# A two-block layer on one core: first weights loaded ahead of the input, low parts ahead of the squares, modulation rows transposed and summed on VectorE

## The chip, the cores and the metric

The kernel runs on one core of a Trainium2 chip. The metric is the device time of one execution in microseconds: the median of three runs of the kernel before is 1922.47 us, from 1920.07 to 1923.03 us. The engines are named as the profile names them: PE (TensorE), DVE (VectorE), ACT (ScalarE), POOL (GpSimd), SP (the queue that issues most DMAs).

## The reference, cut to what matters

Two blocks work on x, 512 tokens of 1024 features, all in float32. The change lies at the start of the first block and in the preparation of the second:

```python
# first block, layer 0
h = rms_norm(x, mix_norm_g[0])            # x * rsqrt(mean(x*x) + EPS) * gain
z = h @ hg_w_in[0]                        # 13 column slots of 256; the first 6 are q and f
m = memory_attention(z[..., -MEM_W:], rms_norm(mem, mem_norm_g[layer]), w_mem_kv[layer], ...)
...                                       # gated recurrence, conv FFN, layer 1
# second block
mod_l = silu(c) @ w_ada + b_ada           # 1024 -> 3072: shift, scale, gate
mod_c = silu(c_ctx) @ w_ada + b_ada       # the same weights for the context vector
h_lat = rmsnorm(x, norm_g) * (1.0 + sc_l) + sh_l
```

So three things come together at the start: the norm of x, the first projections of its layer, and two rows of 3072 modulation numbers, which are needed much later but computed early.

## The kernel before, in words

**Weights.** All weight matrices are cut into slots of 128 x 2048 numbers, used in a fixed order (slot 0 is S_Z0, slots 6 to 9 are S_M, the key and value weights of the memory attention, slots 10 on are S_Z0B). Float32 accuracy comes from splitting: SP loads a slot into wraw (line 334, two buffers), ACT rounds it to a high part whi (`conv`, line 1211), POOL subtracts to get the low part wlo (`lo`, line 1095), and PE runs three matmuls per tile, high by high, high by low, low by high (lines 385, 403 to 405). Buffers alternate with the slot's parity. `conv(s)` waits until slot s-2 is used up (semaphore used), and the load of slot s until the low part of slot s-2 is done (lo_ready).

**Activations.** PE transposes x (line 477) in eight chunks; DVE copies a chunk out of PSUM (line 1724) into xT; ACT makes the high part hh with the norm's gain (`hi_x`, line 1225) and DVE the low part hl (`lo_x`, line 1719). ACT also squares each chunk (`squares`, line 1234), and DVE adds up the squares (`add_sq`, lines 1704 and 1706). `first_slot` (lines 403 to 405) uses chunk k as soon as its low part is there; `norm_sum` (lines 483 and 485) then sums the squares over the features, and the norm is applied to the results.

**Order.** Every engine's list is written out by hand, and each engine runs its list in order. What waits on one engine holds all that stands behind it there. PSUM is eight banks (`ps`): slots write banks 0 to 3, and a slot waits until DVE has emptied the slot two before it (emptied).

**Modulation.** `ada_slot` (line 465) multiplies twelve slots of w_ada with the two vectors, 32 partitions wide, in four partition groups; DVE copies the result to arow (line 1764): 12 tiles of 128 x 256, in which rows 32g and 32g+1 hold the two partial rows of group g. Before, a 0/1 matrix `sel` sums the four groups and transposes at once: 24 matmuls of two columns each (line 570), into PSUM; DVE adds the bias (line 1795) and prepares the scale (lines 1797 and 1799). Then come the projections of the memory (`mem_proj`, slots 6 and 7 for layer 0, 8 and 9 for layer 1). DVE empties these four slots into km and vm (lines 1805 and 1807), ACT squares km (line 1291), and PE sums these squares after slot 9 (line 603).

The four orders that meet around slots 6 to 9 are: on ACT, the high parts of the normed memory for layer 0 (eight, line 1221), conv(6), the same for layer 1 (eight), conv(7), conv(8), the square of km0 (which waits for emptied of slot 6), conv(9); on DVE the splits of the normed memory (lines 1787 and 1682), the modulation, then km and vm; on POOL the low parts of slots 6 to 9; on PE the code above.

Of the kernel before, what the change touches and what calls it, by code (L numbers as in the profile page):

```python
# [19 lines left out]
AX = mybir.AxisListType.X  # L20
# [43 lines left out]
for _name, _c in VEC:  # L64
# [4 lines left out]

CON = [("ones", 128), ("ident", 128), ("inv", 1), ("e1", 1), ("e64", 1), ("e192", 1), ("sel", 2), ("qks", 1), ("qke", 1), ("b64", 128), ("rot", 128), ("causal", 128), ("winmask", 128),  # L70
       ("lvl", 448)]
# [26 lines left out]
def build(nc, dr, out):  # L98
# [120 lines left out]
    with ExitStack() as ctx:  # L219
        def sem(name):  # L220
            return ctx.enter_context(nc.semaphore(name))
# [23 lines left out]
        cs_zero = sem("cs_zero")  # L245
        ada_used, ada_cs, ada_row, ada_t, mod_ready = (sem(n) for n in ("ada_used", "ada_cs", "ada_row", "ada_t", "mod_ready"))
        bm_ready, ctx_used = sem("bm_ready"), sem("ctx_used")
# [77 lines left out]
        def _(sp):  # L325
            def load_x(q):
                sp.dma_start(xtok[:, :, 256 * q:256 * q + 256],
                             dr["x"].rearrange("a (t p) d -> p (a t) d", p=P)[:, :, 256 * q:256 * q + 256]).then_inc(x_in[q], 16)
# [19 lines left out]

            load_x(0)
            load_x(1)  # L350
            load(0, dr["w0"][0])
            load_x(2)
            load_x(3)
            load(1, dr["w0"][1])
# [22 lines left out]
        def _(pe):  # L377
# [102 lines left out]
            def norm_sum(n):  # L480

                pe.wait_ge(sq_added, 8 * n + 7)
                mm(ps[:, 7, :], cc("ones"), sqacc, start=True, stop=False)
                pe.wait_ge(sq_ready, 8 * n + 8)
                mm(ps[:, 7, :], cc("ones"), tb[1], start=False, stop=True).then_inc(sum_ready, 1)
# [52 lines left out]

            first_slot(S_Z0, 0, nx_lo)
            norm_sum(0)  # L540
            pe.wait_ge(m_in, 16)
            for n in range(4):
# [4 lines left out]
                last.then_inc(tr, 1)  # L547
            pe.wait_ge(ada_cs, 1)
            for a in range(2):
                ada_slot(a)  # L550
            mid_slot(1)
# [13 lines left out]
            mid_slot(5)  # L565
            for tt in range(4):
                nc.tensor.transpose(ps[:, 5, 48 + tt:49 + tt], rstdn[0:1, tt * P:(tt + 1) * P], cc("ident")[0:1, 0:1])
            pe.wait_ge(ada_row, 6)
            for n in range(24):
                last = mm(ps[:, 5, 2 * n:2 * n + 2], arow[:, n // 2, n % 2 * P:n % 2 * P + P], cc("sel"), start=True, stop=True)  # L570
            last.then_inc(ada_t, 1)

# [17 lines left out]

            mem_proj(0)
            mem_proj(1)
            pe.wait_ge(mod_ready, 1)
# [594 lines left out]
        def _(act):  # L1188
# [58 lines left out]
            def x_chunk(k):  # L1247
                act.wait_ge(ev, k + 1)
                hi_x("mix0", k)
            squares(0, x_chunk, range(4))  # L1250
            conv_upto(0)
            act.dma_start(con[:, NC0:NC], dr["con"][:, NC0:NC]).then_inc(k_in, 16)
            act.dma_start(mtok[:], dr["mem"].rearrange("a (t p) d -> p (a t) d", p=P)).then_inc(m_in, 16)
            for a in range(3):
                load_ada(a)
            squares(0, x_chunk, range(4, 8))
            act.wait_ge(k_in, 16)
            conv_upto(1)
            rnorm(0, ps[:, 7, :], rstdn[:], 1.0 / D, cc("e1"))
            conv_upto(2)  # L1260
# [409 lines left out]
        def _(dve):  # L1670
# [51 lines left out]
            for n in range(8):  # L1722
                dve.wait_ge(tr, n + 1)
                V.tensor_copy(xT[:, n, :], ps[:, 4 + n % 2, :]).then_inc(ev, 1)
                if n >= 1:
                    lo_x(0, "mix0", n - 1)
                    add_sq(0, n - 1)
            lo_x(0, "mix0", 7)
            add_sq(0, 7)

# [30 lines left out]
            def ada_rows(r):  # L1761

                dve.wait_ge(ada_used, 2 * r + 2)
                V.tensor_copy(arow[:, 2 * r:2 * r + 2, :].rearrange("p a b -> p (a b)"), ps[:, 6 + r % 2, :]).then_inc(ada_row, 1)

            for n in range(4):
                dve.wait_ge(tr, 8 + n + 1)
                V.tensor_copy(memT[:, 2 * n:2 * n + 2, :].rearrange("p a b -> p (a b)"), ps[:, 4 + n % 2, :]).then_inc(ev, 1)
# [16 lines left out]
            for l in range(2):  # L1785
                for k in range(8):
                    split(lambda t: STT(out=t, in0=memT[:, k, :], scalar=vv(f"mem{l}", k), in1=msq[:, 2, :],
                                        op0=ALU.mult, op1=ALU.mult), mh[l][:, k, :], ml[l][:, k, :], wd=NMEM)
                flush()
                if l == 0:  # L1790
                    take_z0(5)

            dve.wait_ge(ada_t, 1)
            link(V.tensor_copy(rtok, ps[:, 5, 48:52]))
            link(TT(mod.rearrange("p (n c) -> p n c", c=2), ps[:, 5, 0:48].rearrange("p (n c) -> p n c", c=2),
                    vv("bada", 0, 24).unsqueeze(2).to_broadcast([P, 24, 2]), ALU.add))
# [593 lines left out]
def constants():  # L2390
# [15 lines left out]
    for l in range(7):  # L2406
        h = 64 >> l
        t = np.arange(64)
        c["lvl"][:, 64 * l:64 * l + 64] = i[:, None] // h == 2 * (t // h)[None, :]
    for g in range(4):  # L2410
        c["sel"][32 * g, 0] = c["sel"][32 * g + 1, 1] = 1
    c["qks"][:64], c["qks"][64:] = 1, 1 / 192
# [71 lines left out]
```

## Time and profile before

| what | value |
|---|---|
| median of three runs | 1922.47 us (1920.07 to 1923.03) |
| the profiled execution's own time | 1922.74 us |
| its span | 1920.7 us |
| PE busy | 1838.5 us, 96% of the span |
| DVE, ACT, POOL busy | 904.9, 729.9, 725.0 us |
| first matmul of slot 0 | 19.91 us after the span's start |
| first matmul after slot 9 (line 603) | 139.81 us |

The span is what the profile covers; the rest of the execution's time lies around it. The change touches the first 140 us. There the views to read are the timeline, which shows each engine's list in time with what ended an idle stretch, and the busy time by stretch, which has a column for PE's granted clock (1.00 is 2.4 GHz, 0.50 is 1.2 GHz).

### The profile page before, as it was taken

The numbers are of one execution on the slowest core, as the hardware profiler recorded it, in microseconds if no ns is written. First come the engines' busy times: TensorE is split into PE (matmuls) and PEld (weight loads), VectorE is DVE, ScalarE is ACT, GpSimd is POOL, SyncE is SP. The second block draws the span as 40 slices with busy tenths as digits, with TensorE's granted clock in tenths as the row PEclk, the third lists the DMA queues.
The fourth block names the chain that finished last, engine by engine and source line by source line (L and its number), as shares of the span: only waits on it lengthen the run. The fifth ranks groups of instructions, "written<-read, shape, count | busy, mean of one in ns | idle before, by whom it ended". The sixth has DMA issues, their size and how long they took to land.

```text
span 1920.7 us, 24551 instructions
## 1 busy us (share of the span) xinstructions
PE 1838.5 (96%) x9601; PEld 1492.1 (78%) x9601; DVE 904.9 (47%) x1280; ACT 729.9 (38%) x959; POOL 725.0 (38%) x226
## 2 busy tenths in 40 slices
PE   7999988999999999999999999998889999999998
PEld 5799766888888887667888888886777778878876
DVE  5235764565553116664465654005427725313552
ACT  4142133455554224553455555223124532221323
POOL 2253821343443443330343433443223334433321
PEclk9989999999999999999999999999999999999999
DMA  7632100323222232120223232223231122232221
GB/s 262 261 101 97 45 23 26 106 88 109 87 89 81 98 106 83 35 69 20 88 88 109 87 109 75 91 97 110 66 77 45 45 88 87 101 110 88 76 78 44
DMA packets 28663, 170.30 MB, mean 89 GB/s; under 512 B 2992, under 2 KB 5296, under 8 KB 12208
## 3 DMA queue, kind: packets, MB, share of 16 engines
q1 hardware_dynamic: 25200, 151.20, 23.1%
q10 hardware_dynamic: 3392, 18.09, 2.9%
q8 instruction: 52, 0.85, 0.2%
q14 instruction: 19, 0.16, 0.0%
HBM read 167.18 MB, written 2.10 MB: 88 GB/s over the span
## 4 chain that ended last, share of the span: by engine, by line
PE 67%; issue 17%; POOL 7%; DVE 6%; ACT 2%; DMA 0%; POOLq 0%; DVEq 0%; ACTq 0%
PE ps L385 40%; PE ps L764 12%; POOL wlo L1095 5%; POOL hk L1121 1%; DVE scr L2161 1%; PE ps L1016 1%; PE ps L1026 1%; PE ps L509 1%; PE ps L999 1%; PE ps L1027 1%; PE ps L1028 1%; PE ps L511 1%; PE ps L510 1%; PE ps L855 1%; PE ps L878 1%
## 5 line engine op out<-in xcount | busy, mean ns | idle before, releaser
L1095 POOL TENSOR_TENSOR wlo<-wraw,whi 128x2048 fp32r<-128x2048 f32 (+3 forms) x153 | 649.8, 4247 | 1073.9 <-ACT whi L1211 1056.0
L385 PE MATMUL ps<-hh,whi 128*128 128x512 f32 x1344 | 527.5, 392 | 2.3 <-DVE sig L2331 1.6
L385 PE MATMUL ps<-hh,wlo 128*128 128x512 f32 x1344 | 523.1, 389 | 0.0
L385 PE MATMUL ps<-hl,whi 128*128 128x512 f32 x1344 | 523.1, 389 | 0.0
L1211 ACT ACTIVATE whi<-wraw 128x2048 fp32r<-128x2048 f32 (+3 forms) x149 | 265.1, 1779 | 384.9 <-PE ps L385 308.1
L385 PEld LDWEIGHTS ps<-hh,whi 128*128 128x128 f32 x1344 | 252.3, 188 | 59.0 <-issue 3.6
L385 PEld LDWEIGHTS ps<-hl,whi 128*128 128x128 f32 x1344 | 252.4, 188 | 52.8 <-issue 1.2
L385 PEld LDWEIGHTS ps<-hh,wlo 128*128 128x128 f32 x1344 | 252.3, 188 | 52.6
L1997 DVE SCALAR_TENSOR_TENSOR scr<-ps,vec,scr 128x510 f32<-128x510 f32 (+1 forms) x176 | 120.2, 745 | 93.1 <-ACT scr L1413 93.1
L764 PE MATMUL ps<-gh,whi 128*128 128x512 f32 x352 | 137.1, 389 | 1.3 <-DVE gl L2012 1.3
L764 PE MATMUL ps<-gl,whi 128*128 128x512 f32 x352 | 136.9, 389 | 0.0
L764 PE MATMUL ps<-gh,wlo 128*128 128x512 f32 x352 | 136.9, 389 | 0.0
L2024 DVE TENSOR_TENSOR xT<-xT,ps 128x512 f32<-128x512 f32 x16 | 11.0, 688 | 205.1 <-PE ps L764 205.1
L764 PEld LDWEIGHTS ps<-gh,whi 128*128 128x128 f32 x352 | 66.1, 188 | 15.8 <-issue 2.1
L764 PEld LDWEIGHTS ps<-gh,wlo 128*128 128x128 f32 x352 | 66.1, 188 | 13.7
L764 PEld LDWEIGHTS ps<-gl,whi 128*128 128x128 f32 x352 | 66.1, 188 | 13.6
L2009 DVE TENSOR_TENSOR scr<-scr 128x512 f32<-128x512 f32 x44 | 67.2, 1527 | 4.6
L1993 DVE TENSOR_TENSOR ps<-ps,rstdn 128x512 f32<-128x512 f32 x44 | 30.8, 699 | 76.2 <-PE ps L385 56.2
L1413 ACT ACTIVATE scr<-ps,vec 128x512 f32<-128x512 f32 x88 | 62.8, 764 | 0.0
L1225 ACT ACTIVATE hh<-xT,vec 128x512 fp32r<-128x512 f32 x32 | 23.0, 718 | 94.4 <-DVE xT L2024 55.5
L1418 ACT ACTIVATE gh<-scr 128x512 f32 x44 | 27.8, 632 | 77.6 <-DVE scr L2009 77.6
L1211 ACT ACT_TABLE_LOAD x22 | 28.2, 1283 | 58.5 <-PE ps L385 58.5
(442 smaller groups left out, 2828.3 us busy)
## 6 DMA issues: line engine op xcount, KB each, us to landing
wraw<-in_w SPq DMA_DIRECT2D x63, 1024.0 KB, 4.9
wraw<-in_w0b SPq DMA_DIRECT2D x26, 1024.0 KB, 4.9
wraw<-in_w1o SPq DMA_DIRECT2D x26, 1024.0 KB, 4.9
wraw<-in_wd SPq DMA_DIRECT2D x32, 704.0 KB, 4.1
ada<-in_wada ACTq DMA_DIRECT2D x12, 1024.0 KB, 6.9
xtok<-in_x SPq DMA_DIRECT2D x4, 512.0 KB, 8.0
out<-ytok SPq DMA_DIRECT2D x2, 1024.0 KB, 4.2
wraw<-in_w SPq DMA_DIRECT2D x3, 576.0 KB, 3.9
```

The lines of the kernel that those rows point to most:

```text
L385: last = mm(o, l, r, start=(k == 0 and n == 0), stop=(k == K - 1 and n == 2))
L509: mm(o, w_(0, k), act(0, k), start=(j == 0), stop=False)
L510: mm(o, w_(0, k), act(1, k), start=False, stop=False)
L764: last = mm(ps[:, 4 + n, :], (whi, wlo)[a][:, par, k * P:(k + 1) * P], (gh, gl)[b][:, 11 * hf + k, :], start=(hf == 0 and k == 0 and m == ...
L1095: nc.gpsimd.tensor_tensor(wlo[:, s % 2, 0:wd], wraw[:, s % 2, 0:wd], whi[:, s % 2, 0:wd].bitcast(F32), ALU.subtract).then_inc(lo_ready, 1)
L1211: A(whi[:, s % 2, 0:wd], wraw[:, s % 2, 0:wd], ACT.Copy).then_inc(hi_ready, 1)
L1225: A(hh[:, k, :], xT[:, k, :], ACT.Copy, scale=vv(g, k)).then_inc(nx_hi, 1)
L1413: A(scr[:, 2 * u + ab, :], ps[:, 2 * par + ab, :], ACT.Identity, bias=vec[:, bass.ds(2 * i + col, 1)], scale=vec[:, bass.ds(2 * i + wc, 1) ...
L1418: A(gh[:].rearrange("p c t -> p (c t)")[:, bass.ds((2 * i + u) * T, T)], scr[:, 2 * u, :], ACT.Copy).then_inc(f_hi, 1)
L1993: TT(pa, pa, rstdn[:], ALU.mult).then_inc(f_sc, 1)
L1997: STT(out=dst[:, d:T], in0=src[:, 0:T - d], scalar=vec[:, bass.ds(2 * i + col, 1)], in1=dst[:, d:T], op0=ALU.mult, op1=ALU.add).then_inc(s ...
L2009: TT(a, a, b, ALU.mult).then_inc(f_g, 1)
```

## The change: what it does

1. SP issues the load of weight slot 0 ahead of the four loads of x. Before, it stood behind the first two.
2. On ACT, conv(0) stands ahead of the first chunk's high part, and the squares are taken out of the loop over chunks: all eight stand behind conv(1). On DVE the additions of the squares stand behind the last low part.
3. On PE the first two `ada_slot`s stand between slot 0 and `norm_sum`, in place of behind the memory's transposes.
4. The 24 two-column matmuls with `sel` become 24 transposes of 128 x 128, sixteen ahead of slot 6 (into banks 4 to 7) and eight behind slot 7 (banks 4 and 5). DVE sums the four partition groups with two reductions out of PSUM, one behind slot 5's emptying, one ahead of the bias. The four small transposes of rstdn (line 567 before) go with the second part. The constant `sel` is gone.

```diff
-            load_x(0)
-            load_x(1)
             load(0, dr["w0"][0])
-            load_x(2)
-            load_x(3)
+            for q in range(4):
+                load_x(q)
             load(1, dr["w0"][1])
...
             first_slot(S_Z0, 0, nx_lo)
+            pe.wait_ge(ada_cs, 1)
+            for a in range(2):
+                ada_slot(a)
             norm_sum(0)
...
             mid_slot(5)
-            for tt in range(4):
-                nc.tensor.transpose(ps[:, 5, 48 + tt:49 + tt], rstdn[0:1, tt * P:(tt + 1) * P], cc("ident")[0:1, 0:1])
+            def ada_transposes(n0, n):
+                for j in range(n0, n0 + n):
+                    b, c = 4 + (j - n0) // 4, (j - n0) % 4 * P
+                    last = nc.tensor.transpose(ps[:, b, c:c + P], arow[:, j // 2, j % 2 * P:j % 2 * P + P], cc("ident"))
+                last.then_inc(ada_t, 1)
+
             pe.wait_ge(ada_row, 6)
-            for n in range(24):
-                last = mm(ps[:, 5, 2 * n:2 * n + 2], arow[:, n // 2, n % 2 * P:n % 2 * P + P], cc("sel"), start=True, stop=True)
-            last.then_inc(ada_t, 1)
+            ada_transposes(0, 16)
...
             mem_proj(0)
+            pe.wait_ge(ada_sum, 1)
+            for tt in range(4):
+                nc.tensor.transpose(ps[:, 6, tt:tt + 1], rstdn[0:1, tt * P:(tt + 1) * P], cc("ident")[0:1, 0:1])
+            ada_transposes(16, 8)
             mem_proj(1)
...
-            squares(0, x_chunk, range(4))
             conv_upto(0)
+            for k in range(4):
+                x_chunk(k)
             act.dma_start(con[:, NC0:NC], dr["con"][:, NC0:NC]).then_inc(k_in, 16)
...
-            squares(0, x_chunk, range(4, 8))
+            for k in range(4, 8):
+                x_chunk(k)
             act.wait_ge(k_in, 16)
             conv_upto(1)
+            squares(0, lambda k: None)
             rnorm(0, ps[:, 7, :], rstdn[:], 1.0 / D, cc("e1"))
...
                     lo_x(0, "mix0", n - 1)
-                    add_sq(0, n - 1)
             lo_x(0, "mix0", 7)
-            add_sq(0, 7)
+            for n in range(8):
+                add_sq(0, n)
...
+            def ada_groups(b0, n):
+                dve.wait_ge(ada_t, b0 // 4 + 1)
+                V.tensor_reduce(mod[:, 8 * b0:8 * b0 + 8 * n].rearrange("p (n c) -> p n c", c=2),
+                                ps[:, 4:4 + n, :].rearrange("p b (n g r) -> p (b n) r g", g=4, r=32)[:, :, 0:2, :],
+                                AX, ALU.add).then_inc(ada_sum, 1)
...
                 if l == 0:
                     take_z0(5)
-
-            dve.wait_ge(ada_t, 1)
-            link(V.tensor_copy(rtok, ps[:, 5, 48:52]))
-            link(TT(mod.rearrange("p (n c) -> p n c", c=2), ps[:, 5, 0:48].rearrange("p (n c) -> p n c", c=2),
+                    ada_groups(0, 4)
+
+            ada_groups(4, 2)
+            link(V.tensor_copy(rtok, ps[:, 6, 0:4]))
+            dve.wait_ge(ada_sum, 2)
+            link(TT(mod.rearrange("p (n c) -> p n c", c=2), mod.rearrange("p (n c) -> p n c", c=2),
                     vv("bada", 0, 24).unsqueeze(2).to_broadcast([P, 24, 2]), ALU.add))
```

On ACT at the start of the program, before (hh is the high part of x, scr a square, whi a weight slot's high part):

```order
L1245 ACT_TABLE_LOAD
L1225 ACTIVATE hh<-xT,vec 128x512
L1234 ACTIVATE scr<-xT 128x512
L1225 ACTIVATE hh<-xT,vec 128x512
L1234 ACTIVATE scr<-xT 128x512
L1225 ACTIVATE hh<-xT,vec 128x512
L1234 ACTIVATE scr<-xT 128x512
L1225 ACTIVATE hh<-xT,vec 128x512
L1234 ACTIVATE scr<-xT 128x512
L1211 ACTIVATE whi<-wraw 128x2048
L1252 DMA con<-in_con 128x960
L1253 DMA mtok<-in_mem 128x2x1024
```

The same place of ACT in the changed kernel:

```order
L1250 ACT_TABLE_LOAD
L1216 ACTIVATE whi<-wraw 128x2048
L1230 ACTIVATE hh<-xT,vec 128x512 x4
L1258 DMA con<-in_con 128x960
L1259 DMA mtok<-in_mem 128x2x1024
L1204 DMA ada<-in_wada 128x2048 x3
L1230 ACTIVATE hh<-xT,vec 128x512 x4
L1216 ACTIVATE whi<-wraw 128x2048
L1239 ACTIVATE scr<-xT 128x512 x8
```

The first weight slot's rounding moved ahead of every chunk, and the squares behind the second slot's.

On DVE between the last splits of the normed memory (ml_69) and the emptying of slots 6 to 9 (km_82, vm_83, km_60, vm_61), before; the brackets name the semaphores a row waits for:

```order
L1682 TENSOR_TENSOR ml_69<-scr,mh_67 128x256 [waits thi_ready] x2
L1794 COPY small<-ps 128x4 [waits ada_t]
L1795 TENSOR_TENSOR small<-ps,vec 128x48 [waits ch_dve]
L1797 TENSOR_SCALAR small<-small 128x16 [waits ch_dve]
L1799 TENSOR_TENSOR small<-small,vec 128x16 [waits mod_ready]
L1805 COPY km_82<-ps 128x512 [waits used,ch_dve]
L1807 COPY vm_83<-ps 128x512 [waits used]
```

The same place of DVE in the changed kernel:

```order
L1690 TENSOR_TENSOR ml_69<-scr,mh_67 128x256 [waits thi_ready] x2
L1776 TENSOR_REDUCE small<-ps 128x16 [waits ada_t]
L1809 COPY small<-ps 128x4
L1811 TENSOR_TENSOR small<-small,vec 128x48 [waits ada_sum,ch_dve]
L1813 TENSOR_SCALAR small<-small 128x16 [waits ch_dve]
L1815 TENSOR_TENSOR small<-small,vec 128x16 [waits mod_ready]
L1821 COPY km_82<-ps 128x512 [waits used,ch_dve]
L1823 COPY vm_83<-ps 128x512 [waits used]
```

A reduction came in ahead, and the ada_t for which it waits is now the second one.

On PE in the changed kernel, where slot 7 (weights of vm of layer 0) ends and slot 8 begins:

```order
L384 MATMUL ps<-whi,ml_68 128x256
L384 MATMUL ps<-wlo,mh_66 128x256
L595 MATMUL ps<-con,rstdn 128x1 [waits ada_sum]
L595 MATMUL ps<-con,rstdn 128x1 x3
L568 MATMUL ps<-con,arow 128x128 x8
L384 MATMUL ps<-mh_67,whi 128x256 [waits lo_ready,emptied,split_done]
```

Before, the last matmul of slot 7 was followed directly by the first of slot 8; the twelve transposes between them are what raises the second ada_t.

## Rows read from the trace of the kernel before

**Rows 1.** The page: span, and the chain that ended last by engine.

```profile
span 1920.7 us, 24551 instructions
...
PE 67%; issue 17%; POOL 7%; DVE 6%; ACT 2%; DMA 0%; POOLq 0%; DVEq 0%; ACTq 0%
```

**Rows 2.** Timeline 0 to 60: start us, us, engine line op out<-in xcount [idle <-releaser].

```profile
6.59 1.28 ACT L1245 ACT_TABLE_LOAD   x1
...
11.50 0.69 DVE L1724 COPY xT<-ps 128x512 f32<-128x512 f32 x1
...
12.76 0.69 DVE L1704 TENSOR_TENSOR scr<-scr 128x512 f32<-128x512 f32 x1
...
13.36 0.69 DVE L1724 COPY xT<-ps 128x512 f32<-128x512 f32 x1
...
13.37 1.89 ACT L1211 ACTIVATE whi<-wraw 128x2048 fp32r<-128x2048 f32 x1
...
15.35 4.51 POOL L1095 TENSOR_TENSOR wlo<-wraw,whi 128x2048 fp32r<-128x2048 f32 x1 [14.29 <-ACT whi L1211]
...
15.91 4.50 DVE L1719 SCALAR_TENSOR_TENSOR hl<-xT,vec,hh 128x512 fp32r<-128x512 f32 x1
...
15.97 0.66 PE L477 MATMUL ps<-con,xtok 128*128 128x128 f32 x4 [0.69 <-DVE xT L1724]
...
19.91 0.79 PE L403 MATMUL ps<-hh,whi 128*128 128x512 f32 x1 [3.28 <-POOL wlo L1095]
```

**Rows 3.** Issue to landing of the first weights (issued 1.81 us).

```profile
DMA to landing us min/median/max: 8.5/8.5/8.5
```

**Rows 4.** Busy time by stretch: us, PE, PEld, DVE, ACT, POOL, PEclk, DMA share, GB/s.

```profile
5.00:10.00 5.00, 3.91 (x16) 3.14 (x16) 2.75 (x5) 3.62 (x6) 0.00 (x0) 1.00 1.05 390
```

**Rows 5.** The same view, three stretches chosen for PE's granted clock.

```profile
16.60:18.80 2.20, 0.03 (x1) 0.00 (x0) 2.20 (x1) 0.93 (x2) 2.20 (x1) 1.00 1.05 423
...
19.90:25.60 5.70, 5.69 (x13) 4.45 (x14) 5.50 (x9) 3.33 (x5) 0.00 (x0) 0.50 1.01 421
...
1369.40:1373.90 4.50, 4.47 (x21) 4.47 (x22) 0.00 (x0) 0.00 (x0) 0.00 (x0) 0.50 0.00 0
```

**Rows 6.** Timeline of PE, a matmul after an idle stretch in a later layer.

```profile
1369.43 0.58 PE L385 MATMUL ps<-ch,whi 128*128 128x256 f32 x1 [5.15 <-DVE cl L1682]
```

**Rows 7.** Timeline 33 to 145, engine by engine, in order of time.

```profile
36.69 0.42 PEld L546 LDWEIGHTS ps<-con,mtok 128*128 128x128 f32 x4 [0.58 <-DVE memT L1768]
...
103.15 4.54 POOL L1095 TENSOR_TENSOR wlo<-wraw,whi 128x2048 fp32r<-128x2048 f32 x1 [18.30 <-ACT whi L1211]
...
105.32 8.41 PE L570 MATMUL ps<-con,arow 128*128 128x2 f32 x48
...
106.30 2.07 DVE L1787 SCALAR_TENSOR_TENSOR scr<-memT,vec,msq 128x256 f32<-128x256 f32 x2
...
114.04 1.89 ACT L1211 ACTIVATE whi<-wraw 128x2048 fp32r<-128x2048 f32 x1
...
114.51 0.15 DVE L1794 COPY small<-ps 128x4 f32<-128x4 f32 x1
...
115.15 0.18 DVE L1799 TENSOR_TENSOR small<-small,vec 128x16 f32<-128x16 f32 x1
...
116.01 4.61 POOL L1095 TENSOR_TENSOR wlo<-wraw,whi 128x2048 fp32r<-128x2048 f32 x1 [8.32 <-ACT whi L1211]
...
121.54 0.69 DVE L1805 COPY km<-ps 128x512 f32<-128x512 f32 x1 [6.21 <-PE ps L385]
...
123.29 0.61 ACT L1291 ACTIVATE scr<-km 128x512 f32<-128x512 f32 x1
...
128.21 0.36 PE L385 MATMUL ps<-mh,whi 128*128 128x256 f32 x1 [1.02 <-POOL wlo L1095]
...
139.81 1.02 PE L603 MATMUL ps<-scr,con 128*128 128x512 f32 x2
```

**Rows 8.** Groups by line and shape: mean ns of one reduction from PSUM.

```profile
L2127 DVE TENSOR_REDUCE small<-ps 128x2 f32<-128x256 f32 x3 | 1.3, 424 | 3.5 <-PE ps L860 3.5
```

More of the change, by code:

```diff
@@ L67 @@
 NV = _n
-CON = [("ones", 128), ("ident", 128), ("inv", 1), ("e1", 1), ("e64", 1), ("e192", 1), ("sel", 2), ("qks", 1), ("qke", 1), ("b64", 128), ("rot", 128), ("causal", 128), ("winmask", 128),
+CON = [("ones", 128), ("ident", 128), ("inv", 1), ("e1", 1), ("e64", 1), ("e192", 1), ("qks", 1), ("qke", 1), ("b64", 128), ("rot", 128), ("causal", 128), ("winmask", 128),
        ("lvl", 448)]
@@ L245, in build @@
         cs_zero = sem("cs_zero")
-        ada_used, ada_cs, ada_row, ada_t, mod_ready = (sem(n) for n in ("ada_used", "ada_cs", "ada_row", "ada_t", "mod_ready"))
+        ada_used, ada_cs, ada_row, ada_t, ada_sum, mod_ready = (
+            sem(n) for n in ("ada_used", "ada_cs", "ada_row", "ada_t", "ada_sum", "mod_ready"))
         bm_ready, ctx_used = sem("bm_ready"), sem("ctx_used")
@@ L547, in _ @@
                 last.then_inc(tr, 1)
-            pe.wait_ge(ada_cs, 1)
-            for a in range(2):
-                ada_slot(a)
             mid_slot(1)
@@ L2409, in constants @@
         c["lvl"][:, 64 * l:64 * l + 64] = i[:, None] // h == 2 * (t // h)[None, :]
-    for g in range(4):
-        c["sel"][32 * g, 0] = c["sel"][32 * g + 1, 1] = 1
     c["qks"][:64], c["qks"][64:] = 1, 1 / 192
```

## The prediction, written before the changed kernel ran

> **What bounds the kernel now.** The page comes first: PE carries 67% of the chain that ended last, and another 17% is time in which its chain waited for nothing visible [rows 1]. A change at the start is therefore worth what it does to PE's next dense work, and nothing that another engine saves counts until PE starts earlier. The second view is the timeline of the first 145 us, read at two places where PE waits or idles.
>
> At the head, PE starts slot 0 at 19.91, and what it waited for is POOL's low part of slot 0 (15.35 plus 4.51, so 19.86), which began when ACT's rounding of that slot (13.37 plus 1.89) was over [rows 2]. The same stretch shows a second thing: the low part of an x chunk on DVE, issued at 15.91, took 4.50 us in place of its usual 0.7, and ended 0.55 us after POOL's subtraction. A DVE instruction with two SBUF inputs stands still while POOL subtracts. At 106.30 it happens again: two such instructions take 2.07 us, and POOL's subtraction runs from 103.15 to 107.69 [rows 7].
>
> In the middle, the 24 two-column matmuls fill PE from 105.32 to 113.73 [rows 7], 8.4 us for next to no arithmetic. What else must come before slot 7 is on ACT and POOL: conv(7) starts at 114.04, since it stands behind the eight high parts of layer 1's memory, and its low part on POOL ends at 116.01 plus 4.61, 120.62. So slot 7 can't begin before 120.7, however early PE is free. Slot 8 began at 128.21 behind POOL's low part, and slot 9 ended at 139.81; that is 5.80 us for a slot of 48 matmuls at full clock.
>
> **The change, the head.** Slot 0's weights landed at 1.81 plus 8.5, 10.3 us, with two x quarters (1.05 MB) ahead of them [rows 3]. At 390 GB/s [rows 4] these are 2.7 us, so the weights land by 7.6 or earlier, and x everywhere 1 MB, 2.7 us, later. ACT is bound until 7.87 by a table load [rows 2] that follows the vectors' arrival; these now share the DMA engines with the weights, which I put at 0 to 0.9 us later and take as 0.3. So conv(0) runs from 8.2 to 10.1 and POOL from 10.2 to 14.7, 5 us earlier than before. But the first chunk's high part stands behind conv(0) on ACT, so DVE gets to the first low part at about 10.8, in the middle of POOL's run, and stands there until 14.7 (plus the 0.55). All later copies out of PSUM are queued behind it on DVE, PE's transposes need those copies to free their bank, and slot 0 stands behind the last transpose on PE. From 15.2 on, DVE's cycle is a copy and a low part: before it was 13.36 minus 11.50, 1.86, of which the addition took 13.36 minus 12.76, 0.60 [rows 2]; 1.26 is left. The last transposes wait for the sixth copy, three cycles after the third: 15.2 plus 3.8 plus 0.69 is 19.7, plus 0.1 and the 0.66 of four transposes is 20.45. Slot 0 starts at 20.5, 0.6 us later than before. The gain on POOL is eaten by the same 4.5 us standstill, moved from the fifth low part to the first.
>
> The squares go to cover: copies end at about 22.2, the last high part at 22.9, conv(1) at 24.8, and POOL's second subtraction holds the additions until 29.5; seven of 0.69 end near 34.7. PE wants them behind slot 0 and two ada slots: slot 0 alone ends at 20.5 plus 13.4 (13 matmuls in 5.7 us at half clock, then 35 at half that time each [rows 5]), 33.9. The two ada slots are the cover; if it were gone PE would wait 0.8 us. The DMAs that ACT issues behind chunk 3 start some 5 us later, for consumers that come at 34 and later; I cost them at nothing, and their cover is those 12 us.
>
> The clock is the unknown of the head. Before, slot 0 began after 3.3 us of idle PE and ran at 1.2 GHz until 25.6 [rows 2, 5]. Now transposes run up to its start. Either it begins cold as before (nothing gained) or warm, which gives back at most half of 5.7 us, 2.9. I take 0.3 of a gain, since the transposes fill only half of each cycle. Head: +0.3 us, between -2.3 and +1.5.
>
> The row shows the granted clock at 1.00 from 16.6 to 18.8, when PE had run nothing but transposes [rows 5]. The Trainium skill (TensorE: Matmul & The Clock Gate, Part 4: PE-mode transpose) says that transposes don't count as a busy PE for the clock; by that slot 0 always starts cold, and the head would be +0.6 and the whole 1928.5. The row contradicts it, so both stay possible.
>
> **The change, the middle.** Times here are those of before, without the head's shift. The 16 transposes cost 0.105 us each (four in 0.42 [rows 7]), 1.7 us, and end at 107; the first reduction, 128 numbers, is bounded above by the 0.42 us of 256 numbers [rows 8] and lies under the POOL run to 107.69 that holds DVE anyway: nothing. Slot 6 begins at 107.8, where POOL's low part ends, and ends at 113.6. Removing the matmuls saves nothing further, because slot 7 waits for POOL until 120.7: PE idles 7 us. What follows is a restart at half clock. The trace has two such restarts of dense matmuls: 5.7 us at 0.50 after 3.3 us idle (slot 0), and 4.5 us after 5.15 us idle in a later layer [rows 5, 6]. In the latter 21 matmuls take 4.47 us, 0.213 each, where slot 8 has 0.121 (5.80 over 48). Mean 5.1 us at half clock, which loses 5.1 x (1 - 0.121/0.213), 2.2 us. Slot 7 ends at 120.7 plus 5.8 plus 2.2, 128.7, after slot 8 used to begin.
>
> Then the new wait. The last eight transposes (0.84) and the four small ones (0.5 with the switch) end at 130.1. DVE's second reduction (64 numbers, 0.25, bounded by 0.42) waits for them, and queued behind it on DVE are the four small modulation steps (114.51 to 115.33, 0.82) and then the copy of km0 (0.69), which before was done at 122.2 [rows 7]. Slot 8 needs that copy, for the bank. With 0.15 for hand-overs it starts at 132.0: 3.8 us later than 128.21. On ACT, the square of km0 waits for the same copy, and conv(9) is queued behind the square: 132.05 plus 0.61, plus 1.89, plus 4.61 on POOL, plus 0.25 is 139.4. Slot 8 ends at 137.8, slot 9 runs from 139.4 to 145.2, where before it ended at 139.81: +5.4 us. Bounds: without the cold restart 2.2 less, +3.2; with 6.8 us at half clock there and another drop in the 2 us idle ahead of slot 8, +8.4. Behind it PE is dense for three more slots and I see no slack that takes the shift back.
>
> Sum: 0.3 plus 5.4 is +5.7 us on the profiled execution's 1922.74 (span 1920.7 and 2.0 around it), 1928.4. The median stands 0.3 below that execution, so 1928.2.
>
> **The rivals.** *No change that can be told (0.2%, 3.8 us, is what a measurement here can tell).* The middle costs only the new chain, +3.2, because the clock phase is kind, and the head gains up to 2.3: 1922.5 plus 3.2 minus 1.2 (half of it) is 1924.5. For it: the clock's rise after an idle stretch varied, 4.5 and 5.7 us. Against: 7 us is the longest idle of all these.
>
> *Faster.* Conv(7) comes earlier than I think, so slot 7 follows slot 6 directly. Then the four slots run from 107.8 with 1.3 us of transposes and the 1.9 us chain between: 107.8 plus 23.2 plus 3.2 is 134.2, 5.6 us ahead of before, 1917. It decides from a conv(7) that starts before 107. Against: conv(7) stands behind eight high parts whose inputs DVE can't make before POOL lets go at 107.69, and the change leaves that order alone.
>
> *More than slower.* DVE's standstill at the head comes on top of a late vector load and the clock drops twice in the middle: +1.5 plus 8.4, 1932.4.
>
> **How the numbers follow.** The forecast (slower, 1926.3 to 1931) has 0.62, its own range 1926 to 1931; no change 0.23; faster 0.09; above 1931 the worse case with 0.06. The range reaches into the no-change case and to the worse case: 1921 to 1932.5. Faster by over 0.2% is 0.09, within 0.23, slower 0.62 plus 0.06, 0.68.
>
> **What the profile of the changed kernel would show.** Right: POOL's first subtraction begins near 10, the first low part on DVE lasts about 4 us, and slot 0 begins near 20.5. No two-column matmuls; PE idle for about 7 us ahead of slot 7, ended by POOL's low part, and a granted clock of 0.50 behind it. The reduction of 16 outputs on DVE idle for over 10 us until PE, PE waiting about 2 us for DVE's km copy ahead of slot 8, and for POOL ahead of slot 9. Wrong: a first low part of 0.75 us (then the head gains 3 us), slot 7 without a wait, or a matmul of line 603's place (the squares of km) no later than 139.8 plus the head's shift.

## The result, and the profile after

The changed kernel takes 1928.03 us (median of 8 runs, 1924.8 to 1929.91), the kernel before 1921.56 (8 runs, 1916.05 to 1923.16): a ratio of 1.0033, 95% interval 1.0024 to 1.0043, so 4.6 to 8.3 us slower. The forecast was 1928.2 and "slower". The profiled execution took 1928.71 us with a span of 1926.9, against 1922.74 and 1920.7 before. On the page PE's share of the chain that ended last falls from 67 to 65%, and issue, DVE, ACT and DMA rise by one each [rows 1].

```profile
span 1926.9 us, 24506 instructions
...
PE 65%; issue 18%; POOL 7%; DVE 7%; ACT 3%; DMA 1%; POOLq 0%; DVEq 0%; ACTq 0%; SPq 0%
```

The timeline of the head answers [rows 2]. (In the changed file PE's product line is L384, the adaLN pieces are L464, the norm sum is L482.)

```profile
7.74 1.28 ACT L1250 ACT_TABLE_LOAD   x1
...
9.04 1.91 ACT L1216 ACTIVATE whi<-wraw 128x2048 fp32r<-128x2048 f32 x1
...
11.03 4.51 POOL L1100 TENSOR_TENSOR wlo<-wraw,whi 128x2048 fp32r<-128x2048 f32 x1 [9.97 <-ACT whi L1216]
...
11.59 4.50 DVE L1727 SCALAR_TENSOR_TENSOR hl<-xT,vec,hh 128x512 fp32r<-128x512 f32 x1 [0.22 <-ACT hh L1230]
...
17.99 0.33 ACTq L1258 DMA_DIRECT2D con<-in_con  x1
...
18.53 0.68 DVE L1732 COPY xT<-ps 128x512 f32<-128x512 f32 x1
...
18.84 1.97 ACTq L1204 DMA_DIRECT2D ada<-in_wada  x3
...
19.36 2.28 PE L476 MATMUL ps<-con,xtok 128*128 128x128 f32 x8 [0.24 <-DVE xT L1732]
...
20.85 1.34 ACT L1230 ACTIVATE hh<-xT,vec 128x512 fp32r<-128x512 f32 x2 [2.14 <-DVE xT L1732]
...
21.29 0.66 PE L402 MATMUL ps<-hh,whi 128*128 128x512 f32 x1
...
21.61 0.75 DVE L1727 SCALAR_TENSOR_TENSOR hl<-xT,vec,hh 128x512 fp32r<-128x512 f32 x1 [1.14 <-ACT hh L1230]
...
24.89 1.90 ACT L1216 ACTIVATE whi<-wraw 128x2048 fp32r<-128x2048 f32 x1
...
26.87 4.61 POOL L1100 TENSOR_TENSOR wlo<-wraw,whi 128x2048 fp32r<-128x2048 f32 x1 [11.33 <-ACT whi L1216]
...
27.34 4.42 DVE L1714 COPY scr<-scr 128x512 f32<-128x512 f32 x1 [1.57 <-ACT scr L1239]
...
31.88 4.67 DVE L1712 TENSOR_TENSOR scr<-scr 128x512 f32<-128x512 f32 x6
...
32.60 0.63 ACT L1239 ACTIVATE scr<-xT 128x512 f32<-128x512 f32 x1 [0.17 <-DVE scr L1712]
...
36.60 1.12 PE L482 MATMUL ps<-scr,con 128*128 128x512 f32 x2 [2.10 <-DVEq L1709]
...
49.39 0.82 ACTq L1204 DMA_DIRECT2D ada<-in_wada  x2
...
54.25 1.07 PE L464 MATMUL ps<-ada,cspad 128*32 128x256 f32 x16 [0.83 <-DMA ada<-in_wada]
...
69.11 0.51 PE L384 MATMUL ps<-hh,whi 128*128 128x512 f32 x1
```

The last of the same DMA issues and the start of slot 3 in the kernel before:

```profile
13.60 1.42 ACTq L1199 DMA_DIRECT2D ada<-in_wada  x2
...
67.00 0.50 PE L385 MATMUL ps<-hh,whi 128*128 128x512 f32 x1
```

POOL's first low part is done at 15.5 instead of 19.9, and DVE's first low part, which met it, took 4.50 us, as the one in row 15.91 of [rows 2] did. Slot 0 starts at 21.29, with no wait in its row: the transposes run right up to it. The lines at 17.99, 18.84 and 20.85 show a hold on ACT: it issues DMAs until 20.81, and only then makes the high part of chunk 4 (20.85), whose copy out of PSUM was done at 19.21; DVE stands 1.14 us for it. Then two new waits of PE appear, 2.10 us at the norm sum and 0.83 us at an adaLN piece (a slot of w_ada). Slot 3 starts at 69.11 after 67.00: the head costs 2.1 us.

The timeline of the middle answers [rows 7]:

```profile
107.00 1.91 PE L568 MATMUL ps<-con,arow 128*128 128x128 f32 x16
...
109.98 0.36 PE L384 MATMUL ps<-mh,whi 128*128 128x256 f32 x1 [1.06 <-POOL wlo L1100]
...
116.18 3.69 ACT L1216 ACTIVATE whi<-wraw 128x2048 fp32r<-128x2048 f32 x2
...
118.16 9.10 POOL L1100 TENSOR_TENSOR wlo<-wraw,whi 128x2048 fp32r<-128x2048 f32 x2 [8.32 <-ACT whi L1216]
...
122.80 0.55 PE L384 MATMUL ps<-whi,mh 128*128 128x256 f32 x1 [6.84 <-POOL wlo L1100]
...
131.11 1.09 PE L568 MATMUL ps<-con,arow 128*128 128x128 f32 x8
...
132.24 0.23 DVE L1776 TENSOR_REDUCE small<-ps 128x16 f32<-128x64 f32 x1 [15.50 <-PE ps L568]
...
133.23 0.69 DVE L1821 COPY km<-ps 128x512 f32<-128x512 f32 x1
...
133.95 0.63 ACT L1299 ACTIVATE scr<-km 128x512 f32<-128x512 f32 x1 [14.07 <-DVE km L1821]
134.02 0.36 PE L384 MATMUL ps<-mh,whi 128*128 128x256 f32 x1 [1.82 <-issue]
...
136.46 4.60 POOL L1100 TENSOR_TENSOR wlo<-wraw,whi 128x2048 fp32r<-128x2048 f32 x1 [9.21 <-ACT whi L1216]
...
147.08 1.02 PE L608 MATMUL ps<-scr,con 128*128 128x512 f32 x2
```

Read it as a chain: the transposes leave PE free at 109, slot 6 is over at 115.8, slot 7 waits 6.84 us for POOL; behind slot 7 come transposes, reduction, modulation steps, the km0 copy (done at 133.92), and only then slot 8. The row of slot 8 names no engine for its 1.82 us ("issue"); that they are the wait for the km0 copy is shown by experiment 2, which moves the copy. Line 608 (line 603 before) stands at 147.08 after 139.81: +7.27, less the head's 2.1, 5.2 us for the middle. PE's granted clock, in the view of stretches:

```profile
21.00:32.40 11.40, 11.40 (x52) 9.39 (x50) 8.97 (x8) 6.08 (x8) 4.61 (x1) 1.00 0.96 376
...
122.80:127.70 4.90, 4.90 (x24) 4.90 (x25) 0.00 (x0) 0.00 (x0) 4.46 (x1) 0.52 0.64 214
...
134.00:138.00 4.00, 3.98 (x21) 4.00 (x22) 0.52 (x1) 2.38 (x2) 1.54 (x1) 0.57 0.00 0
```

Slot 0 runs at full clock from its second product on (they start 0.23 us apart), where before it had 5.7 us at 0.50 [rows 5]; slots 7 and 8 each begin with some 4 to 5 us near half (0.50 is 1.2 GHz, 1.00 is 2.4). Later one thing comes back. In the kernel before the clock fell near 180 us, in the products of hq and hk (line 632); in the changed kernel's trace it stayed at 1.00 there. The shift, which had grown from 7.3 to 7.9 us by the start of these products (178.07 and 185.94), goes to 6.2 us and stays so to the end. The row of before:

```profile
179.20:182.60 3.40, 3.40 (x19) 3.40 (x18) 0.00 (x0) 0.00 (x0) 3.40 (x1) 0.50 0.02 5
```

A run's time goes with how much of it is at half clock: of 35 runs of the kernel before, the eight with a mean granted clock of 0.980 average 1923.3 us, the four with 0.990 average 1916.1.

### The profile page after: what moved, and what is told of

Its sections match the earlier page's. It is cut to its first block, busy times and chain, and to the rows that moved or that the text cites. A ratio compares the mean times of both kernels' runs of the same rounds, so it can differ in the third digit from the quotient of the medians.

```text
span 1926.9 us, 24506 instructions
## 1 busy us (share of the span) xinstructions
PE 1831.7 (95%) x9577; PEld 1485.1 (77%) x9577; DVE 903.2 (47%) x1282; ACT 730.4 (38%) x959; POOL 723.3 (38%) x226
## 4 chain that ended last, share of the span: by engine, by line
PE 65%; issue 18%; POOL 7%; DVE 7%; ACT 3%; DMA 1%; POOLq 0%; DVEq 0%; ACTq 0%; SPq 0%
PE ps L384 38%; PE ps L769 12%; POOL wlo L1100 5%; POOL hk L1126 1%; DVE scr L2177 1%; PE ps L1021 1%; PE ps L1031 1%; PE ps L508 1%; PE ps L1004 1%; PE ps L1032 1%; PE ps L1033 1%; PE ps L510 1%; PE ps L509 1%; PE ps L860 1%; PE ps L883 1%
## 5 line engine op out<-in xcount | busy, mean ns | idle before, releaser
L384 PE MATMUL ps<-hh,whi 128*128 128x512 f32 x1344 | 527.8, 393 | 2.4 <-DVE sig L2347 1.6
L384 PE MATMUL ps<-hh,wlo 128*128 128x512 f32 x1344 | 523.5, 390 | 0.0
L384 PE MATMUL ps<-hl,whi 128*128 128x512 f32 x1344 | 523.5, 390 | 0.0
L384 PEld LDWEIGHTS ps<-hh,whi 128*128 128x128 f32 x1344 | 252.3, 188 | 58.7 <-issue 3.2
L384 PEld LDWEIGHTS ps<-hh,wlo 128*128 128x128 f32 x1344 | 252.3, 188 | 52.8
L384 PEld LDWEIGHTS ps<-hl,whi 128*128 128x128 f32 x1344 | 252.4, 188 | 52.4 <-issue 1.2
```

The costliest lines, as they stand in the source:

```text
L384: last = mm(o, l, r, start=(k == 0 and n == 0), stop=(k == K - 1 and n == 2))
```

## The experiments

Each kernel below was compared with runs of the kernel before on the same chip; differences of medians are given with the interval of the ratio, and sizes under 2 us are read from traces. "In the trace" means the shift of a named row. The head has a spread of its own there: in the four profiled kernels with the head of before (before, e2, e10, e12) slot 3 starts between 66.17 and 67.00, in the five with the head of the changed kernel (after, e1, e3, e4, e7) between 68.96 and 69.69. So the head's loss is clear of the spread; by these traces it lies between 2.0 and 3.5 us, and 2.1 is the value of one pair.

**1. Head or modulation.** Two kernels, each with one part of the change and the other part of before.

```diff
 e1: load(0, w0) ahead of load_x(0..3); conv_upto(0) ahead of the chunks;
     squares and add_sq behind all chunks; ada_slot(0, 1) ahead of the norm sum
 e2: no "sel"; ada_transposes and ada_groups in place of the 24 matmuls
```

> The new loading and conversion order of the head, with the 0/1 matrix product for the modulation as before. My theory: the head alone loses 2.1 us by the time of the first adaLN piece of load_ada(3) (the norm sum waited 2.1 us for DVE's additions, 0.8 us for ada(3)), and the modulation loses the other 5.2; so this kernel is 1 to 3 us slower than before (some 1923 to 1925 us by the median of before, 1921.6), and 3 to 6 us faster than after. Rival A: the two pieces of adaLN behind slot 0 and the lead of w0 pay, slot 0 ends 1.1 us earlier in after's trace, and the whole head is a gain that the modulation hides: 1 to 3 us faster than before. Rival B: the half-clock stretch of 3.4 us ahead of the lv products (179 us in before's trace) goes or stays by the head alone, which moves the time by 1.7 us whatever the head does.

> The head as before, the modulation rows transposed and added on VectorE. My theory: the path from the end of slot 6 to the first product of slot 9 is 5.2 us longer than with the 0/1 matrix (slot 8 waits for the second reduction, the modulation chain and the km0 copy, the high parts of slot 9 wait for km0's square), so 4 to 6 us slower than before (1925.5 to 1927.5). If the half-clock stretch at 179 us goes with the shift, as it did in after, 3 to 4.5. Rival: the 8.4 us of TensorE that the 0/1 products took are saved and the head eats them up: 5 to 8 us faster than before.

Head only: 1922.94 us, +0.6 (ratio 1.0002, 0.9991 to 1.0014). Modulation only: 1926.16, +3.8 (1.0018, 1.0009 to 1.0027). The second is a little under its forecast of 4 to 6. In the traces the head alone is at +2.7 by slot 3 (slot 0's first seven products came 0.43 us apart this time, for 0.23 in the changed kernel), and modulation only has line 608's place at +5.2 though its slot 3 is 0.5 us early. So the modulation is the larger part, and neither rival that promised a gain holds. The head alone can't be told from nothing in the times; its +2 is a number of the traces.

**2. The wait ahead of slots 8 and 9.** Two ways to take the km0 copy out of the new chain.

```diff
 e3  -ada_transposes(0, 16) ... ada_transposes(16, 8)
     +ada_transposes(8, 16) ... ada_transposes(0, 8)
     +take_m(0)            # copies of km0, vm0
      ada_groups(...)      # second reduction
 e4   first half of mem_proj(0)
     +rtok transposes; ada_transposes(16, 8)
      second half of mem_proj(0)
```

> The changed kernel, with transposes 8 to 23 ahead of slot 6 and 0 to 7 behind slot 7, so that the copies of km0 and vm0 can stand ahead of the second reduction on VectorE (km0 lies over the rows that pieces 8 to 11 leave). My theory: the km0 copy runs during slot 7's wait for its low parts, its square at about 117 us instead of 134.0, slot 8 starts at the end of the second transposes (132.2) or behind the vm0 copy at most (132.8) instead of 134.0, and ScalarE converts for slot 9 some 14 us earlier; POOL's low parts for slot 9 begin as soon as slot 7 frees their buffer (131 instead of 136.5). Slot 9 then ends its wait 3 to 5 us earlier: 3 to 5 us faster than after. Rival: the 7 us idle ahead of slot 7, with the half clock behind it, is the price, and slot 9 waits for POOL however early km0 is copied: under 1 us faster than after.

> The changed kernel, with the four transposes of rtok and the last eight of the modulation rows moved from behind slot 7 to between slots 6 and 7, where TensorE idles 6.8 us. My theory: slot 7 itself starts when its low parts are there, as before (122.8); the 1.4 us of transposes behind slot 7 go, and the second reduction, the modulation chain and the km0 copy (2 us together) run beside slot 7, so slot 8 starts at 130.8 instead of 134.0, and the square of km0 and the conversion for slot 9 come some 14 us earlier: 3 to 5 us faster than after. Rival (slot 9 waits for POOL's low parts alone, whose time is set by slot 7's end): slot 8 earlier, slot 9 as before, under 1 us faster than after.

e3: 1925.21, +2.9 on before (1.0015, 1.0006 to 1.0024); e4: 1925.52, +3.2 (1.0020, 1.0009 to 1.0031); the changed kernel was at +6.5. In the traces line 608 comes 3.1 and 3.0 us ahead of the changed kernel's; by the times alone the intervals touch or overlap its own. The e4 timeline:

```profile
116.44 1.09 PE L568 MATMUL ps<-con,arow 128*128 128x128 f32 x8
...
118.56 0.69 DVE L1822 COPY km<-ps 128x512 f32<-128x512 f32 x1
...
131.49 1.91 ACT L1217 ACTIVATE whi<-wraw 128x2048 fp32r<-128x2048 f32 x1 [10.89 <-PE ps L384]
...
138.23 0.35 PE L384 MATMUL ps<-whi,mh 128*128 128x256 f32 x1 [1.01 <-POOL wlo L1101]
```

The km0 copy is done at 119 instead of 134, conv(9) starts when slot 7 frees its buffer and not behind the square, and slot 8 follows slot 7 at once, at full clock. Slot 9 then waits 1.01 us for POOL, so the rival has a part, but not the "under 1 us". In e3, which leaves the gap ahead of slot 7 empty, neither slot 8 nor slot 9 waits. In e4 the second transposes stand in the gap, and slot 7 still begins at half clock (0.50 from 123.05 to 128.05). So some 3 of the middle's 5 us are this chain.

**3. The half clock behind the idle stretch.**

```diff
 e7   first half of mem_proj(0)
     +pe.wait_ge(ada_sum, 1)
     +for n in range(26): mm(ps[:, 7, :], hh[:, 0, 0:P], hh[:, 0, :])
```

> The changed kernel with 26 throwaway matmuls (128x512, into a PSUM bank that nothing reads in that time; the outputs don't depend on them) between slots 6 and 7, where TensorE idles 6.8 us; they fill some 5.9 us. It prices the half-clock stretch alone: slot 7 starts when POOL's low part is there, at 122.8, as before. My theory: slot 7 runs at full clock and ends at 128.6 instead of 130.8, and slot 8, whose own half-clock stretch of 3.6 us goes too if 3.2 us of transposes and wait do not bring it back, ends 2.2 to 3.7 us earlier: 2 to 3.5 us faster than after. Rival: the clock falls all the same or slot 9 waits for POOL's low part however early slot 7 ends: under 0.5 us faster.

1926.65, +4.5 (1.0021, 1.0011 to 1.0030), 2 us under the changed kernel's +6.5, with intervals that overlap. In the trace slot 7 starts 0.3 us later than there and line 608 comes 1.8 us earlier. Its stretches of slots 7 and 8:

```profile
123.10:128.90 5.80, 5.75 (x48) 5.79 (x48) 0.00 (x0) 0.00 (x0) 4.56 (x1) 1.00 0.63 192
132.30:138.10 5.80, 5.80 (x48) 5.78 (x48) 0.49 (x1) 2.37 (x2) 3.36 (x1) 1.00 0.01 3
```

All 48 products of a slot in 5.80 us, twice. Work without use in the gap pays here: slot 7 takes 5.8 us and not 8.0. Part of the gain is given back, since slot 9 waits 1.20 us for POOL.

**4. The two stalls of the head.**

```diff
 e5      x_chunk(4..7)
     +squares
      conv_upto(1)
     -squares
 e6   conv_upto(2)
     +load_ada(3); load_ada(4)
      squares of the memory
     -load_ada(3); load_ada(4)
```

> The changed kernel, with ScalarE's squares of the input ahead of its conversion for slot 1 (in the changed kernel they stand behind it, so that DVE's additions run into POOL's low part for slot 1 and the norm sum waits 2.1 us). My theory: the additions end before 34.5 us, the norm sum follows the adaLN pieces without a wait, and everything behind comes 1.5 to 2.1 us earlier: 1 to 2 us faster than after. Rival (the head is set by the input, which lands 3 us later behind w0, and what is won at the norm sum is lost again at the next wait, slot 1's low part, which POOL now starts 5 us later, or ada(3)): slot 1 starts at most 0.5 us earlier, no difference.

> The changed kernel, with the DMA issues of ada pieces 3 and 4 on ScalarE's queue ahead of the squares of the memory. My theory: the wait of 0.83 us for ada piece 3 at 54.2 us goes, nothing else moves: 0.8 us faster than after, no more than the runs can just tell. Rival (the issues, about 2 us for a pair on ScalarE's queue ahead of a conversion in the head, are no cheaper where they go, and push the squares of the memory and the next conversion back): the wait goes and as much comes at the reduction of the squares or at slot 2: no difference.

e5: 1927.33, +5.1 (1.0024, 1.0015 to 1.0034). e6: 1927.20, +5.0 (1.0025, 1.0013 to 1.0037). The times alone don't part them from the changed kernel; the traces do. One row of e5, and one of e6:

```profile
35.32 1.12 PE L482 MATMUL ps<-scr,con 128*128 128x512 f32 x2
```

```profile
52.33 1.93 PE L464 MATMUL ps<-ada,cspad 128*32 128x256 f32 x32
```

Each has lost the wait that it was made for, and nothing took its place: slot 1 starts 1.3 us earlier in e5, slot 2 1.05 us earlier in e6. Of the rivals, e5's allowed 0.5 us and e6's none; the pair of issues in e6 took 0.83 us (39.42), not the 2 that its text supposed.

**5. Putting them together.** The woven kernel has both head mends, the early second transposes of e4, and this:

```diff
 ACT  high parts of layer 0's memory
     +conv_upto(7)
      high parts 0..3 of layer 1
     +conv_upto(8)
      high parts 4..7 of layer 1
 DVE  splits 0..4 of layer 1
     +second reduction; copy of km0
      splits 5..7
```

> The changed kernel with squares and ada loads moved as in the two kernels above, the second transposes between slots 6 and 7, ScalarE's conversion for slot 7 ahead of the high parts of layer 1's memory and that for slot 8 behind four of them, and the second reduction, the modulation chain and the km0 copy among VectorE's splits of layer 1. My theory: slot 7's low part is there some 7 us earlier, POOL runs slots 6 to 9 without a gap and sets the pace (4.6 us each against 5.8 of TensorE), no wait over 1.5 us is left between slots 6 and 9, the clock stays at full, and slot 9 ends 4 us before that of the kernel before; with the head no worse than before, 3 to 6 us faster than before (1916 to 1919). Rival A: VectorE's splits for layer 1, pushed back and held by POOL running without a gap (an operation of 0.2 to 0.5 us takes 4.5 us where a POOL subtraction is under way), become the wait of slot 8: no faster than e4's kernel. Rival B: the gain ahead of slot 9 is given back at the lv products, 30 us on, where VectorE is the bound.

1918.80 us, 3.4 below the kernel before (0.9980, 0.9969 to 0.9990). In the trace slot 3 starts 1.1 us and line 608's place comes 3.7 us ahead of before. Of its timeline and of its stretches:

```profile
104.01 1.92 ACT L1217 ACTIVATE whi<-wraw 128x2048 fp32r<-128x2048 f32 x1 [2.01 <-PE ps L384]
...
116.01 4.63 DVE L1693 TENSOR_TENSOR ml<-scr,mh 128x256 fp32r<-128x256 f32 x1 [0.28 <-ACT mh L1227]
...
122.98 0.39 PE L384 MATMUL ps<-mh,whi 128*128 128x256 f32 x1 [3.09 <-DVE ml L1693]
```

```profile
123.00:128.80 5.80, 5.80 (x36) 5.80 (x37) 1.25 (x4) 1.80 (x1) 3.92 (x1) 0.71 0.27 116
```

conv(7) starts at 104 instead of 116 and slot 7 follows slot 6. Rival A holds in part: DVE's splits stand twice behind POOL (4.83 us at 106.86, 4.63 at 116.01) and make slot 8 wait 3.09 us, with a half-clock stretch after it. So the time came out within the forecast although two of its steps, no wait over 1.5 us and a full clock, failed. Rival B doesn't show: at the products of hq and hk, where PE waits 1.8 us for DVE in both kernels, the woven one is still 3.7 us ahead (174.36 against 178.07).

**6. What the gain is made of.**

```diff
 e9   before + new head + both mends of 4; modulation by "sel"
 e10  before + conv_upto(7) ahead of layer 1's high parts
 e12  woven, head of before
 e13  woven + 12 throwaway matmuls ahead of slot 8
```

> The kernel before with the new loading and conversion order of the head, and its two stalls mended (ScalarE's squares ahead of the conversion for slot 1, the issues of ada pieces 3 and 4 ahead of the squares of the memory); the modulation by the 0/1 matrix as before. My theory: the load and conversion order itself is a small gain, hidden in the changed kernel by the norm sum's wait of 2.1 us and the wait of 0.8 us for ada piece 3: slot 2 begins 1.1 us earlier than in before, as in the woven kernel's trace (65.9 against 67.0), and the time falls by about 1 us. Rival: the weights ahead of the input delay the first transposes by 3 us, which is lost for good; no faster than before, or 0.5 to 1 us slower.

> The kernel before with one move: ScalarE's conversion for slot 7 ahead of the high parts of layer 1's memory, as in the woven kernel; head and 0/1 matrix as before. My theory: no difference (within 0.5 us). There slots 6 and 7 don't wait for weights; slot 8 waits for POOL's low part, which follows a conversion that waits for slot 6 to end (121.3, behind the two-column matmuls and 4 us of half clock), and none of that moves. So the woven kernel's gain needs TensorE to be free at 107. Rival: the order of ScalarE's queue is the whole gain, and the transposed modulation is worth nothing: 2 to 3 us faster than before.

> The woven kernel (transposes between slots 6 and 7, conversions for slots 7 and 8 early, second reduction and km0 copy among the splits) with the head of the kernel before. My theory: the woven kernel's gain is 1.1 us in the head and 2.6 us between slots 6 and 9 in its trace, so this one is 2 to 3 us faster than before and about 1 us slower than the woven one. Rival: the head makes all of the difference, or the two don't add, since the shift of the head decides what the clock does later: as fast as before, or as fast as the woven one.

> The woven kernel with 12 throwaway matmuls (128x512, into an idle PSUM bank; the outputs don't depend on them) between slots 7 and 8, where TensorE idles 3.1 us for VectorE's splits; they fill 2.7 us. In the woven kernel the granted clock over slot 8 is 0.71 behind that idle time, which loses 1.7 us of 5.8. My theory: slot 8 starts at the same time at full clock, slot 9 ends up to 1.7 us earlier unless it then waits for POOL's low part (124.9 to 129.5, against slot 8's end at 128.8), so 0.7 to 1.7 us faster than the woven kernel. Rival: the clock falls in spite of them or the gain is given back at slot 9: no difference from the woven kernel.

e9: 1919.90, -3.1 (0.9983, 0.9972 to 0.9993). A gain, but the trace puts only 0.2 us of it at slot 3 (which the expectation calls slot 2) and 0.7 at line 603's place; another 1.6 is the half-clock stretch near 180 us, which this run didn't have. In the three traces with the mended head (woven, e9, e13) slot 3 starts at 65.91, 66.78 and 66.72, within the 66.17 to 67.00 of the old one or a little before it: the mended head no longer has the loss of 2 us, and a gain over the old one isn't shown.

e10: 1919.87, -3.2 (0.9987, 0.9977 to 0.9997). My theory said none, the rival 2 to 3 us, and by the time alone the rival is right. The trace agrees with the theory in the middle: the whole kernel is 0.65 us early from slot 1 on, ahead of the edit, and so it is behind it.

```profile
127.55 0.36 PE L385 MATMUL ps<-mh,whi 128*128 128x256 f32 x1 [1.02 <-POOL wlo L1095]
...
139.16 1.02 PE L603 MATMUL ps<-scr,con 128*128 128x512 f32 x2
```

Slot 8 still waits 1.02 us for POOL, as in [rows 7]. So the interval says faster and the trace, of a run of 1921.49 us, shows no place for it. What separates them stays open, and it bears on e9 and e12 too: on this chip all three come out 3.1 to 3.2 us ahead, so that their times are no evidence for one edit rather than another, and only the traces size them.

e12: 1919.94, -3.1 (0.9985, 0.9975 to 0.9994), as fast as the woven kernel within the intervals. Its trace gains 2.75 us between slot 3 and line 603's place, the woven one 2.6: the middle is shown by the traces, the 1 us of the head isn't resolved.

e13: 1915.72, -7.3 (0.9964, 0.9952 to 0.9975), the fastest of all. A stretch of it that holds the throwaway products and most of slot 8:

```profile
122.50:128.30 5.80, 5.46 (x42) 4.96 (x41) 2.39 (x8) 2.74 (x3) 2.63 (x1) 1.00 0.42 170
```

Full clock where the woven kernel had 0.71; from slot 3 to line 603's place it is 0.7 us faster than that, since slot 9 now waits 0.62 us for POOL. Most of the timed step lies elsewhere: near 180 us this trace has no half-clock stretch, the woven one has (some 1.6 us). The trace of e12 has none there either and is as far at line 603's place (136.23 in both), so what makes e13's times 4 us shorter than e12's isn't shown.

## Why the prediction was right, and where it wasn't

**The middle: right in its steps and its size** (+5.2 against +5.4). Slot 7 waited for POOL (7 us of idle PE forecast, 6.84 seen), restarted at half clock (2.2 us forecast; slot 7 took 8.0 instead of 5.8), and slot 8 waited for the km0 copy behind reduction and modulation steps: forecast 132.0, and 134.02 less the head's 2.1 is 131.9. The km0 square held conv(9) on ACT. Experiments 2 and 3 price the pieces: about 3 us for the new chain, 2 for the half clock. They overlap, as slot 8's own half-clock stretch belongs to both. One thing ended otherwise: slot 9 did not wait for POOL, because slot 8, slowed by the clock in its first 4 us, took 7.26 us and was over at 141.28, after the low part (141.06). The sum had a wait of 1.6 us there and no second fall of the clock; the one took the other's place, which is luck too. In e6 and e7, where slot 8 ran at full clock, slot 9 waits 1.20 us.

**The head: the failed step is the cover of the squares and of ACT's DMA issues** (+0.3 forecast, +2.1 seen, beyond its bound of +1.5). The additions were to end near 34.7 (seven of 0.69 from 29.5 make 34.3), under two adaLN pieces; they ended at 36.55. Two things made the last chunks and conv(1) 2 us late. The vectors' table load came 1.15 us later than before, not 0.3 and beyond the 0.9 that bounded it; that also made slot 0 begin at 21.29 and not 20.5. And the DMA issues behind chunk 3, costed at nothing because their data is wanted late, held ACT itself until 20.81, and with it chunk 4's high part and DVE, 1.14 us. Before, the same issues (12.23 to 15.02) lay for the most part beside conv(0) [rows 2], which now runs ahead of them; no run here moves them, so this price is read from the trace alone. POOL's second low part thus held the first addition until 31.8, not 29.5. The six that were left came 0.80 us apart, not 0.69, as each waits for a semaphore of the one before (ACT's squares wait for them, 0.17 us each, not they for ACT). And slot 0 ran warm, the better branch of the clock, so that the products that should have covered the additions ended 1.3 us early, at 32.56 and not 33.9. The clock's gift went into the norm sum's wait. The issues of load_ada(3) and (4) at 49.39, queued behind squares that were late in turn, cost another 0.83 us. Experiment 4 shows both waits to be just that, by removing them.

**The sum was saved by luck.** 2.1 plus 5.2 is 7.3, and the trace had it at line 608, where 5.7 was forecast. The 1.6 that came back near 180 us is a clock stretch that 8 of the 14 profiled kernels have and 6 don't; the forecast had no term for it.

**The rule on transposes** (the Trainium skill, TensorE: Matmul & The Clock Gate, Part 4: PE-mode transpose) would have slot 0 start cold. Here the trace disagrees: PE ran nothing but transposes from 8.70 on, and from slot 0's second product on the clock is 1.00. So it is in e7. But in seven of the eight other kernels with this order of loads one to six further products came 0.4 us apart, behind the same transposes, so the warm start is not sure either. (The column of the clock is not enough to see this: in e1, e5 and e13 it says 1.00 from 21.5 to 23.0 us while the products come 0.43 apart.)

## What to carry to other kernels

Here removing 8.4 us of work from the bounding engine was worth nothing, because the next step's input was late anyway: look first at what stands behind the removed work, and move that input's producer with it. The gap opened on PE was paid twice, once as idle and once at half clock behind it. Work that must be done soon (the second transposes) is worth moving into such a gap, though in e4 its 1.4 us left slot 7 at half clock; products of no use that filled nearly all of it kept the clock up. And before costing an edit at nothing, add up the whole queue that serves as its cover, under the faster branch of the unknown as well as the slower, and ask what a DMA issue holds up on the engine that issues it, not only when its data is wanted.

## What I had not expected of the hardware

The removed matmuls ran at half clock in most of their stretch although PE had no idle time in it, and so did the 4 us of slot 6 behind them. Two rows of before:

```profile
106.60:113.50 6.90, 6.90 (x38) 6.90 (x38) 6.60 (x14) 2.90 (x7) 1.09 (x1) 0.57 0.46 154
...
113.60:117.60 4.00, 4.00 (x20) 4.00 (x21) 1.48 (x7) 2.22 (x2) 1.59 (x1) 0.50 0.00 0
```

With the transposes in their place slot 6 runs at full clock (109.98 to 115.8). The prediction overlooked this gain of 1.9 us (slot 6 took 113.59 to 121.27); it was worth nothing, as slot 7 waits for POOL either way. And the 1.82 us of idle PE ahead of slot 8 of the changed kernel were followed by a half-clock stretch, the same 1.82 us in the kernel of experiment 3 were not. Last, what stands still beside a POOL subtraction is not only an operation with two SBUF inputs, as the prediction had it: the copy within SBUF at 27.34 took 4.42 us.
